# Splitting the first layer of a compression network into rounded parts, and moving its chain of steps

## The chip, the cores and the metric

The kernel runs on one core of one Trainium2 chip. The metric is the device time of one execution in microseconds (us). The time before is 964.91 us, the median of 3 runs from 964.79 to 965.11. Engines are named as in the profile: PE is TensorE's matmuls, PEld its weight loads, DVE is VectorE, ACT is ScalarE, POOL is GpSimd, SP is SyncE, which issues nearly all DMAs.

## The reference

Two transformer blocks run one after the other on 512 tokens of width 1024. The first block mixes four kinds of attention. The second block has sparse attention over compressed, selected and windowed keys and a gated MLP, then a SwiGLU feed-forward. What the change touches is the compression network of the second block, which turns overlapping blocks of 32 keys (and of 32 values) into one compressed key (value) each:

```python
def compress_tokens(t, pos_emb, w1, w2):      # t [B, 2 groups, 512, 64]
    chunks = t.reshape(B, G, n_chunks, CMP_STRIDE, dh)            # stride 16
    blocks = jnp.concatenate([chunks[:, :, i:i + n_cmp] for i in range(r)], axis=3)
    blocks = (blocks + pos_emb).reshape(B, G, n_cmp, CMP_BLOCK * dh)   # [.., 31, 2048]
    return jax.nn.gelu(blocks @ w1) @ w2      # w1 [2048, 256], w2 [256, 64]
...
    kc = compress_tokens(heads_kv(k_c), cmp_pos_k, cmp_w1_k, cmp_w2_k)
    vc = compress_tokens(heads_kv(v_c), cmp_pos_v, cmp_w1_v, cmp_w2_v)
```

`blocks @ w1` is done once for keys and once for values; each has 62 rows (31 blocks, 2 groups), 2048 terms and 256 columns.

## The kernel before

All large products are fp32 products made of three fp32r passes: both operands are split into a rounded high part and a residue, and high x high, high x residue and residue x high are summed in PSUM. A weight tile of 128 rows is a slot: its high part is written by ACT (L1859), its residue by POOL (L2756), into a ring of 6 slots, four products ahead of use. SP loads the raw weights two half chunks ahead and waits for POOL before it overwrites one (L1174).

The program is one list of steps, made by `make_timeline`; each engine walks that list and issues its own part of every step, in order. The second block's input product `in2` has five column chunks of 8 slots, and each slot is multiplied for four token tiles, so its 160 products (q0 to q159) are the clock of the plan. A product of chunk 1 is three passes of 512 columns, one of chunk 2 three passes of 384. Small steps are put ahead of a product by `PLAN`; `follows` and the `lags` hold a step back until what it needs has been issued. Steps due at one product are sorted by `rank`.

The steps around the change are these, in the order in which they stand before the change (the number is the product that they come ahead of):

- `w1_v` is loaded before the second half of the output product `out1`, `w1_k` after it; both are 2 MB on SP's queue (L1267). `out1` has 16 products of 12 passes, and is followed by `in2`.
- ev in2 0: chunk 0 is taken out of PSUM (after q31). gates (q38): ACT an exponential, DVE two instructions (L2539, L2540).
- qt cmp 0 to 3 (q41, q45, q49, q53): four PE transposes each into the bank TR (L1627), four DVE copies to `cmpT` (L2358, L2361).
- blocks (q55): DVE adds the position rows, eight instructions (L2510).
- ev in2 1 (after q63). qt q 0 to 3 (q64, q65, q67, q69): four PE transposes of the queries, two ACT instructions for the high part (L1925), two DVE instructions for the residue (L2350).
- hidden (q64, q65, q67, q69): `blocks @ w1`, eight of sixteen matmuls each, keys first, in plain fp32 (L1753). Then one ACT Gelu from PSUM (L2061).
- hid_t (q67, q72): two transposes into TR (L1762), DVE copies to `hidT` and `hidV`. cmpkv (q74): the second layer (L1770, L1773), then DVE (L2529 to L2534).
- qt slc 0 to 3 (q69, q71, q75, q79): two transposes into TR, one ACT (L1931), one DVE (L2365). CS 0 (q77) is the first score of the compressed keys (L1784).

There is one bank TR. Every step that transposes first waits until all earlier uses of TR have been read:

```python
            def wait_tr(step):
                if nth[step]:
                    pe.wait_ge(tr_out, nth[step])
```

Of the kernel before, what the change touches and what calls it, by code (L numbers as in the profile page):

```python
# [7 lines left out]
F32 = mybir.dt.float32  # L8
F32R = mybir.dt.float32r
# [147 lines left out]
def follows(step):  # L157
# [74 lines left out]
    if kind in ("gm_a", "gm_b", "gm", "gm_w"):  # L232
# [13 lines left out]
          ("hid_t", "hidden"): 26}  # L246
PLAN = {'lags': (3, 2, 3, 0, 3, 2, 0, 3, 2, 0, 1, 0, 2, 5, 0, 8, 0, 4, 3, 1, 0, 0, 2, 0, 1, 0, 1), 'norm_fox': (42, 11, 7, 5), 'logf': 63, 'C': (84, 4), 'fox': (83, 8, 3, 7, 10), 'norm_moba': (104, 8, 3, 21), 'moba': (130, 7, 6, 4, 11), 'qt_sb': (162, 3), 'sb': (174, 11, 3, 8, 12, 18, 3, 29), 'norm_swa': (196, 6, 4, 11), 'swa': (232, 5, 1, 5, 10), 'gates1': (234, 260), 'gx_out1': (237, -13), 'xt_out1': (256, 0), 'out1': (69,), 'qt_cmp': (41, 4), 'gates2': 38, 'blocks': 55, 'hidden': (64, 65, 67, 69), 'hid_t': (67, 72), 'cmpkv': 70, 'qt_q': (63, 2), 'qt_slc': (67, 4), 'qt_win': (105, 6), 'cmp': (77, 3, 3, 5, 6), 'slc': (88, 6, 2, 6, 10), 'win': (136, 6, 2, 6, 10), 'gelu': (135, 158), 'gm_a': (138, 4), 'gm_b': (146, 5), 'gm_w': (144, 13), 'gm': (162, 6), 'xt_out2': (182, 1), 'out2': (46, 43, 51, 45), 'pow_fox': (0, 1, 0, 0), 'pow_moba': (0, 0, 0, 0), 'pow_swa': (0, 2, 0, 2)}

def make_timeline(first, n_slots):  # L250
# [38 lines left out]
    def quarter(phase, c, n, t):  # L289
# [12 lines left out]
        "gx": 4.2, "xt": 4.4, "blocks": 5, "hidden": 6, "hid_t": 6.5, "gelu": 6, "cmpkv": 7, "gm_w": 8, "gm_a": 9, "gm": 10,  # L302
    }
# [90 lines left out]
    def out_product(phase, after, begun):  # L394

        hf = halves(phase)[1]
        for c in range(2):
            for n in range(KD):  # L400
# [178 lines left out]
def hybrid_two_block_kernel(nc, a, c, out):  # L579
# [20 lines left out]
    with ExitStack() as ctx:  # L600
# [62 lines left out]
        zv = at("zv", 151, [NT, 512])  # L663
        hidT = at("hidT", 151, [2, 2, 64])
        hidV = at("hidV", 152, [2, 2, P])
        hid_nat = at("hid_nat", 154, [2, 256])
        w1 = [at("w1_k", 159, [16, 256]), at("w1_v", 191, [16, 256])]

# [319 lines left out]
        def ones_and_v(name, h, j):  # L988
# [139 lines left out]
        def _(sp):  # L1128
# [129 lines left out]
            def load_w1(kv):  # L1258
                if kv:

# [40 lines left out]
            def load_gain(n, name, pre):  # L1301
# [16 lines left out]
                index["out1", 0, 0]: [lambda: load_gain(0, "norm_mix_pre_2", (xt_lo, nth["xt", "in1", 3, 1] + 1))],  # L1318
                index["out1", 1, 0]: [load_x_again, lambda: load_w1(1)],
                index["in2", 1, 0]: [lambda: load_w1(0)],  # L1320
                index["in2", 3, 0]: [load_bias2, lambda: load_gain(0, "norm_ffn_pre_2", (gx_done, nth["gx", "in2", 3, 1] + 1))],
# [34 lines left out]
        def _(pe):  # L1356
# [43 lines left out]
            for step in timeline:  # L1400
# [421 lines left out]
        def _(act):  # L1822
# [21 lines left out]
            for step in timeline:  # L1844
# [249 lines left out]
        def _(dve):  # L2094
# [29 lines left out]
            for step in timeline:  # L2124
# [372 lines left out]
                elif what == "blocks":  # L2497
# [3 lines left out]
                    for v in range(2):  # L2501
                        for g in range(2):
                            dve.memset(blocks[:, v, :, 32 * g + NCMP:32 * g + 32], 0.0)
                            src = cmpT[:, v, g, 0:480 + 32].rearrange("p (i u) -> p i u", u=16)
                            for hb in range(2):
# [4 lines left out]
                                last = dve.tensor_tensor(dst, s_, pp, ALU.add)  # L2510
                    last.then_inc(blk_done, 1)
# [309 lines left out]
```

## Time and profile before

| | |
|---|---|
| median of 3 runs | 964.91 us |
| profiled execution, its own time | 964.92 us |
| its span, first to last instruction | 962.7 us |
| outside the span | 2.2 us |
| PE busy | 946.2 us (98%) |
| DVE / ACT / POOL busy | 569.4 / 419.7 / 369.0 us |
| mean granted TensorE clock | 0.998 of 2.4 GHz |

Busy shares are averages over stages. A matmul's listed duration overlaps with the next one's, so the pace of a stream is read from starts, or from the busy time of a group divided by its count. Names lose their digits in the profile: `w_k` is `w1_k`, `nat` is `nat2`.

### The profile page before, as it was taken

To read this page: it belongs to the slowest core of one execution; us is meant where nothing else is said; L and a number is where in the kernel's file an instruction comes from. 1 tells how busy PE (TensorE), PEld (TensorE's weight loads), DVE (VectorE), ACT (ScalarE), POOL (GpSimd) and SP (SyncE) were. 2 spreads that over 40 slices of the span, in tenths; PEclk is the share of its full clock that TensorE was granted. 3 is DMA by queue.
4 is the path that set the end of the run, shared out by engine and by line. 5 is a ranking of instruction groups with operands and counts; after the bars stand their busy time and mean duration, and the time that the engine had idled before them with its cause. 6 is when DMAs were issued, how large, how long until landed. Compare 5 with 4: busy or idle time off the path is not lost.

```text
span 962.7 us, 14693 instructions
## 1 busy us (share of the span) xinstructions
PE 946.2 (98%) x5579; PEld 823.8 (86%) x5579; DVE 569.4 (59%) x1083; ACT 419.7 (44%) x730; POOL 369.0 (38%) x442
## 2 busy tenths in 40 slices
PE   9999999999999999999999999999999999999997
PEld 8878887878888898688888888888999999988886
DVE  2764445388554356384558743888899999711114
ACT  5334325265555263345464633544444444433332
POOL 5771551246435454122223036597000000366561
PEclk9999999999999999999999999999999999999999
DMA  7374243112144252231211112226322442122312
GB/s 234 120 199 99 66 143 99 45 44 66 44 147 160 70 175 66 76 122 45 72 62 65 45 44 89 74 69 213 116 89 89 128 136 88 46 88 91 124 47 88
DMA packets 74758, 93.44 MB, mean 97 GB/s; under 512 B 15332, under 2 KB 53777, under 8 KB 74688
## 3 DMA queue, kind: packets, MB, share of 16 engines
q1 hardware_dynamic: 74256, 91.91, 29.9%
q8 instruction: 45, 0.74, 0.3%
q10 hardware_dynamic: 432, 0.59, 0.2%
q14 instruction: 25, 0.20, 0.1%
HBM read 90.09 MB, written 7.12 MB: 101 GB/s over the span
## 4 chain that ended last, share of the span: by engine, by line
PE 90%; DVE 4%; ACT 2%; issue 2%; DMA 1%; POOL 0%; SPq 0%; DVEq 0%; POOLq 0%; ACTq 0%
PE psum L1360 52%; PE psum L1421 17%; PE psum L1701 6%; PE psum L1661 4%; PE psum L1676 3%; PE psum L1753 1%; PE psum L1487 1%; PE psum L1627 1%; PE psum L1729 1%; PE psum L1743 1%; PE psum L1714 1%; DMA RAW<-in_w_in_dram 1%; PE psum L1640 1%; PE psum L1799 0%; DVE R L2730 0%
## 5 line engine op out<-in xcount | busy, mean ns | idle before, releaser
L1360 PE MATMUL psum<-WR,XT 128*128 128x512 f32 (+3 forms) x1620 | 390.5, 387 | 1.0 <-ACT R L1031 0.7
L2756 POOL TENSOR_TENSOR WR<-RAW,WR 128x256 fp32r<-128x256 f32 (+3 forms) x320 | 259.9, 841 | 321.0 <-ACT WR L1859 320.9
L1360 PEld LDWEIGHTS psum<-WR,XT 128*128 128x128 f32 x1620 | 285.9, 188 | 51.5 <-issue 4.1
L2756 POOL TENSOR_TENSOR WR<-RAW_B,WR 128x256 fp32r<-128x256 f32 x88 | 71.6, 837 | 202.7 <-ACT WR L1859 202.7
L1859 ACT ACTIVATE WR<-RAW 128x512 fp32r<-128x512 f32 (+3 forms) x160 | 93.4, 603 | 83.5 <-PE psum L1360 69.4
L1360 PE MATMUL psum<-WR,TT 128*128 128x512 f32 x528 | 119.9, 389 | 0.0
L1360 PEld LDWEIGHTS psum<-WR,TT 128*128 128x128 f32 x528 | 99.0, 188 | 20.5
L2034 ACT ACTIVATE prob<-prob,st 128x512 f32<-128x512 f32 (+2 forms) x112 | 58.4, 545 | 92.6 <-DVE st L2418 83.5
L1701 PEld LDWEIGHTS psum<-ones_up,probT 128*128 128x128 f32 x536 | 70.7, 191 | 7.1 <-issue 1.3
L1701 PE MATMUL psum<-ones_up,probT 128*128 128x128 f32 x536 | 72.7, 275 | 0.1
L1421 PE MATMUL psum<-TT,WR 128*128 128x256 f32 x576 | 71.7, 283 | 0.0
L1421 PEld LDWEIGHTS psum<-TT,WR 128*128 128x128 f32 x576 | 70.3, 192 | 0.0
L1360 PE MATMUL psum<-XT,WR 128*128 128x512 f32 (+1 forms) x324 | 67.4, 367 | 0.0
L2613 DVE TENSOR_TENSOR TT<-actT,TT 128x512 fp32r<-128x512 f32 x22 | 17.6, 801 | 84.2 <-ACT TT L2090 84.1
L1360 PEld LDWEIGHTS psum<-XT,WR 128*128 128x128 f32 x324 | 56.2, 188 | 10.1 <-DVE XT L2241 0.2
L1859 ACT ACTIVATE WR<-RAW_B 128x512 fp32r<-128x512 f32 x44 | 27.2, 630 | 70.3 <-PE psum L1360 67.8
L2793 POOL TENSOR_TENSOR st<-st 128x8 f32<-128x8 f32 (+2 forms) x27 | 32.5, 1204 | 65.4 <-DVE st L2316 28.9
L1421 PE MATMUL psum<-XT,WR 128*128 128x256 f32 x432 | 54.1, 283 | 0.0
L1421 PEld LDWEIGHTS psum<-XT,WR 128*128 128x128 f32 x432 | 52.9, 192 | 0.1
L1676 PE MATMUL psum<-ident_sb,prob 128*128 128x128 f32 x268 | 43.1, 276 | 1.9 <-DVE probT L1096 1.2
L1096 ACT ACTIVATE probT<-psum 128x512 f32<-128x512 f32 (+2 forms) x52 | 25.2, 485 | 36.0 <-PE psum L1676 35.8
L2241 DVE TENSOR_TENSOR XT<-psum,XT 128x512 fp32r<-128x512 f32 x32 | 21.0, 687 | 30.0 <-ACT XT L1915 30.0
(292 smaller groups left out, 1254.0 us busy)
## 6 DMA issues: line engine op xcount, KB each, us to landing
RAW<-in_w_gate_up_dram SPq DMA_DIRECT2D x28, 512.0 KB, 5.0
RAW<-in_w_in_dram SPq DMA_DIRECT2D x13, 1024.0 KB, 5.2
RAW_B<-in_w_down_dram SPq DMA_DIRECT2D x11, 1024.0 KB, 5.0
RAW<-in_w_out_dram SPq DMA_DIRECT2D x8, 1024.0 KB, 5.3
RAW_B<-in_w_gate_up_dram SPq DMA_DIRECT2D x16, 512.0 KB, 6.0
RAW<-in_w_in_dram SPq DMA_DIRECT2D x13, 512.0 KB, 4.9
rep_scratch<-rows_scratch SPq DMA_DIRECT2D x12, 320.0 KB, 6.6
RAW<-in_w_in_dram SPq DMA_DIRECT2D x4, 768.0 KB, 4.3
```

The source lines that it names most:

```text
L1096: (eng.activation(dst, src, ACT.Copy) if eng is nc.scalar else eng.tensor_copy(dst, src)).then_inc(tr_out, 1)
L1360: last = pe.matmul(outp, stationary(x), moving(y), start=start and n == 0, stop=stop and n == 2)
L1421: last = pe.matmul(bank[:, 256 * m:256 * m + 256], w[:, k, y, P * m:P * m + P], x_[:, k, z, :], start=fresh and (k, m, y, z) == (0, 0, 0, ...
L1661: last = pe.matmul(bank[:, col:col + m * P], q_of(name, h)[:, P * i:P * i + P], k_of(name, h, x)[:, P * j:P * (j + m)], start=x == 0, stop ...
L1676: last = pe.transpose(TR[:, P * q:P * q + P], buf[:, P * q:P * q + P], ident[:, :])
L1701: last = pe.matmul(OB[:, P * i:P * i + P].rearrange("p (x n) -> p x n", x=2), probT[:, at_:at_ + P], ones_and_v(name, h, j + b), start=b = ...
L1859: act.activation(WR[:, s % RING, 0, 0:w], (DOWN_RAW if s >= first["down", 0] else RAW)[:, raw_half[g], q, 0:w], ACT.Copy).then_inc(w_hi, 1)
L2034: last = act.activation(buf[:, col:col + m * P], buf[:, col:col + m * P], ACT.Exp, bias=nm[:, sl + n:sl + n + 1], scale=-1.0)
L2241: dve.tensor_tensor(XT[:, 4 * hf:4 * hf + 4, 1, P * t:P * t + P], (MM[i] if kind_ == "mm" else XB[i]).rearrange("p (q n) -> p q n", q=4), ...
L2613: dve.tensor_tensor(AT[:, kt % 8, 1, :], actT[:, kt, :], AT[:, kt % 8, 0, :].bitcast(F32), ALU.subtract).then_inc(act_lo, 1)
L2756: last = pool.tensor_tensor(WR[:, s % RING, 1, lo:hi], raw[:, raw_half[g], q, lo:hi], WR[:, s % RING, 0, lo:hi].bitcast(F32), ALU.subtract)
L2793: pool.tensor_tensor(dst, src, half[:, 0:1].broadcast_to([P, n]) if n > 1 else half[:, 0:1], ALU.pow).then_inc(r_ready, 1)
```

## The change

The first layer is done in single fp32r passes, and its operands are split for that. `blocks` is copied rounded by ACT and its residue is made by DVE (steps `bp`, keys and values); both parts stand side by side as 128 stationary columns, so that one matmul gives 64 rows of high part and 64 rows of residue. Each of them is multiplied with the high part and with the residue of w1: 16 matmuls of 256 columns in each of the four hidden steps in place of 8 in plain fp32. The weights are split in 16 pairs of rows (steps `w1`): ACT writes the high part of a pair, 128 x 512, and DVE the residue in place. Pairs 0 to 5 come during `out1`, pairs 6 to 15 ahead of q14, 18, 37, 41, 44, 47, 57, 58, 59, 60. The two loads of w1 change places. After the matmuls ACT copies the residue rows, DVE adds the high rows, and then comes Gelu. The plan is moved: qt cmp to q36, 39, 42, 45, blocks to q48, bp to q53 and q56, hidden to q57, 59, 62, 65, hid_t to q62 and 68; cmpkv follows at q70 and qt slc 0 at q67. qt q, qt slc 1 to 3, gates and CS keep their places.

```diff
+OUT1_W1 = [(0, 4), (0, 6), (1, 0), (1, 1), (1, 2), (1, 3)]
     if kind == "hidden":
         kv, part = at
-        return [("hidden", kv, 0)] if part else [("hidden", 0, 1)] if kv else [("blocks",)]
+        out = [("w1", 4 * (2 * kv + part) + 3)] if kv or part else []
+        return out + ([("hidden", kv, 0)] if part else [("hidden", 0, 1)] if kv else [("blocks",), ("bp", 1)])
...
-PLAN = {'lags': (3, 2, 3, 0, 3, 2, 0, 3, 2, 0, 1, 0, 2, 5, 0, 8, 0, 4, 3, 1, 0, 0, 2, 0, 1, 0, 1), 'norm_fox': (42, 11, 7, 5), 'logf': 63, 'C': (84, 4), 'fox': (83, 8, 3, 7, 10), 'norm_moba': (104, 8, 3, 21), 'moba': (130, 7, 6, 4, 11), 'qt_sb': (162, 3), 'sb': (174, 11, 3, 8, 12, 18, 3, 29), 'norm_swa': (196, 6, 4, 11), 'swa': (232, 5, 1, 5, 10), 'gates1': (234, 260), 'gx_out1': (237, -13), 'xt_out1': (256, 0), 'out1': (69,), 'qt_cmp': (41, 4), 'gates2': 38, 'blocks': 55, 'hidden': (64, 65, 67, 69), 'hid_t': (67, 72), 'cmpkv': 70, 'qt_q': (63, 2), 'qt_slc': (67, 4), 'qt_win': (105, 6), 'cmp': (77, 3, 3, 5, 6), 'slc': (88, 6, 2, 6, 10), 'win': (136, 6, 2, 6, 10), 'gelu': (135, 158), 'gm_a': (138, 4), 'gm_b': (146, 5), 'gm_w': (144, 13), 'gm': (162, 6), 'xt_out2': (182, 1), 'out2': (46, 43, 51, 45), 'pow_fox': (0, 1, 0, 0), 'pow_moba': (0, 0, 0, 0), 'pow_swa': (0, 2, 0, 2)}
+PLAN = {'lags': (3, 2, 3, 0, 3, 2, 0, 3, 2, 0, 1, 0, 2, 5, 0, 8, 0, 4, 3, 1, 0, 0, 2, 0, 1, 0, 1), 'norm_fox': (42, 11, 7, 5), 'logf': 63, 'C': (84, 4), 'fox': (83, 8, 3, 7, 10), 'norm_moba': (104, 8, 3, 21), 'moba': (130, 7, 6, 4, 11), 'qt_sb': (162, 3), 'sb': (174, 11, 3, 8, 12, 18, 3, 29), 'norm_swa': (196, 6, 4, 11), 'swa': (232, 5, 1, 5, 10), 'gates1': (234, 260), 'gx_out1': (237, -13), 'xt_out1': (256, 0), 'out1': (69,), 'qt_cmp': (36, 3), 'gates2': 38, 'blocks': 48, 'w1': (14, 18, 37, 41, 44, 47, 57, 58, 59, 60), 'bp': (53, 56), 'hidden': (57, 59, 62, 65), 'hid_t': (62, 68), 'cmpkv': 70, 'qt_q': (63, 2), 'qt_slc': (67, 4), 'qt_win': (105, 6), 'cmp': (77, 3, 3, 5, 6), 'slc': (88, 6, 2, 6, 10), 'win': (136, 6, 2, 6, 10), 'gelu': (135, 158), 'gm_a': (138, 4), 'gm_b': (146, 5), 'gm_w': (144, 13), 'gm': (162, 6), 'xt_out2': (182, 1), 'out2': (46, 43, 51, 45), 'pow_fox': (0, 1, 0, 0), 'pow_moba': (0, 0, 0, 0), 'pow_swa': (0, 2, 0, 2)}
...
+                if phase == "out1" and (c, n) in OUT1_W1:
+                    tl.append(("w1", OUT1_W1.index((c, n))))
...
-                index["out1", 1, 0]: [load_x_again, lambda: load_w1(1)],
-                index["in2", 1, 0]: [lambda: load_w1(0)],
+                index["out1", 1, 0]: [load_x_again, lambda: load_w1(0)],
+                index["in2", 1, 0]: [lambda: load_w1(1)],
...
                     if part == 0:
                         wait_sc(step)
-                        pe.wait_ge(s_w1[kv], 16)
-                        pe.wait_ge(blk_done, 1)
+                        pe.wait_ge(blk_done, kv + 1)
+                    pe.wait_ge(w1_lo_done, 4 * (2 * kv + part) + 4)
                     for m in range(8 * part, 8 * part + 8):
-                        last = pe.matmul(SC[nth["hidden", kv, 0] % 2][0:64, 0:256], blocks[:, kv, m, :], w1[kv][:, m, :],
-                                         start=m == 0, stop=m == 15)
-                    if part:
-                        last.then_inc(sc_in, 1)
+                        for x, moving in enumerate((hi_of_w1(16 * kv + m), w1_lo[kv][:, m, :])):
+                            last = pe.matmul(SC[nth["hidden", kv, 0] % 2][:, 0:256], block_parts[kv][:, m, :, :].rearrange("p x n -> p (x n)"), moving,
+                                             start=(m, x) == (0, 0), stop=(m, x) == (15, 1))
+                    last.then_inc(sc_in if part else w1_used, 1)
...
+                elif what == "w1":
+                    pair = step[1]
+                    kv, m = divmod(2 * pair, 16)
+                    act.wait_ge(s_w1[kv], 16)
+                    if pair == 0:
+                        act.wait_ge(o_in, max(nth["O", "swa", 3, 1], nth["OS", 3]) + 1)
+                    if pair == 6:
+                        act.wait_ge(gx_done, nth["gx", "in2", 3, 1] + 1)
+                    if pair == 8:
+                        act.wait_ge(sq_done, nth["sq", "in2", 3] + 1)
+                    if pair in (12, 14):
+                        act.wait_ge(blk_done, pair // 2 - 5)
+                    act.activation(hi_of_pair(pair), w1[kv][:, m:m + 2, :], ACT.Copy).then_inc(w1_hi_done, 1)
+                elif what == "bp":
+                    v = step[1]
+                    act.wait_ge(blk_raw, v + 1)
+                    if v == 0:
+                        act.wait_ge(tr_in, nth["qt", "cmp", 3] + 1)
+                    act.activation(block_parts[v][:, :, 0, :], blocks[:, v, :, :], ACT.Copy).then_inc(blk_hi, 1)
                 elif what == "hidden" and step[2]:
                     kv = step[1]
                     act.wait_ge(sc_in, nth["hidden", kv, 0] + 1)
-                    if kv == 0:
-                        act.wait_ge(tr_in, nth["qt", "cmp", 3] + 1)
-                    act.activation(hid_nat[0:64, kv, :], SC[nth["hidden", kv, 0] % 2][0:64, 0:256], ACT.Gelu_apprx_tanh).then_inc(hid_act, 1)
+                    act.activation(hid_nat[0:64, kv, :], SC[nth["hidden", kv, 0] % 2][64:128, 0:256], ACT.Copy).then_inc(hid_low, 1)
+                    act.wait_ge(sc_out, nth["hidden", kv, 0] + 1)
+                    act.activation(hid_nat[0:64, kv, :], hid_nat[0:64, kv, :], ACT.Gelu_apprx_tanh).then_inc(hid_act, 1)
...
+                elif what == "bp":
+                    v = step[1]
+                    dve.wait_ge(blk_hi, v + 1)
+                    dve.tensor_tensor(block_parts[v][:, :, 1, :], blocks[:, v, :, :], block_parts[v][:, :, 0, :].bitcast(F32),
+                                      ALU.subtract).then_inc(blk_done, 1)
+                elif what == "w1":
+                    pair = step[1]
+                    kv, m = divmod(2 * pair, 16)
+                    dve.wait_ge(w1_hi_done, pair + 1)
+                    dve.tensor_tensor(w1_lo[kv][:, m:m + 2, :], w1[kv][:, m:m + 2, :], hi_of_pair(pair).bitcast(F32),
+                                      ALU.subtract).then_inc(w1_lo_done, 1)
                 elif what == "hidden" and step[2]:
-                    dve.wait_ge(hid_act, step[1] + 1)
-                    dve.sem_inc(sc_out, 1)
+                    kv = step[1]
+                    dve.wait_ge(hid_low, kv + 1)
+                    dve.tensor_tensor(hid_nat[0:64, kv, :], SC[nth["hidden", kv, 0] % 2][0:64, 0:256], hid_nat[0:64, kv, :],
+                                      ALU.add).then_inc(sc_out, 1)
```

## Rows read from the trace of the kernel before

**Rows 1.** The page, part 1: busy us (share of the span) xinstructions.

```profile
PE 946.2 (98%) x5579; PEld 823.8 (86%) x5579; DVE 569.4 (59%) x1083; ACT 419.7 (44%) x730; POOL 369.0 (38%) x442
```

**Rows 2.** Waits of PE over the span: us in total, times, longest.

```profile
PE psum L1784 <- DVE vbd L2534: 0.5, 1, 0.5
PE psum L1762 <- DVE kS_slc L2365: 0.5, 1, 0.5
```

**Rows 3.** PE's groups by line and shape: busy us, mean ns of one.

```profile
L1421 PE MATMUL psum<-TT,WR 128*128 128x256 f32 x576 | 71.7, 283 | 0.0
...
L1753 PE MATMUL psum<-w_k,blocks 128*64 128x256 f32 x32 | 7.3, 382 | 0.0
```

**Rows 4.** Timeline of PE, 325 to 420: start us, us, line, operation.

```profile
365.12 0.60 PE L1627 MATMUL psum<-ident_sb,cmp_nat 128*128 128x128 f32 x4
365.48 3.00 PE L1360 MATMUL psum<-WR,XT 128*128 128x512 f32 x12
...
375.08 7.78 PE L1360 MATMUL psum<-WR,XT 128*128 128x512 f32 x33
382.70 0.60 PE L1627 MATMUL psum<-ident_sb,nat 128*128 128x128 f32 x4
...
402.43 0.44 PE L1627 MATMUL psum<-ident_sb,k_nat 128*128 128x128 f32 x2
402.62 1.29 PE L1360 MATMUL psum<-WR,XT 128*128 128x384 f32 x6
403.87 0.44 PE L1627 MATMUL psum<-ident_sb,k_nat 128*128 128x128 f32 x2
...
405.32 0.33 PE L1762 MATMUL psum<-ident_sb,hid_nat 64*128 64x64 f32 x2 [0.47 <-DVE kS_slc L2365]
...
406.75 0.56 PE L1770 MATMUL psum<-hidT,w2k 128*128 128x64 f32 x4
...
410.57 1.05 PE L1784 MATMUL psum<-kcS,qS 128*128 128x64 f32 x8 [0.51 <-DVE vbd L2534]
```

**Rows 5.** Timeline of DVE, 320 to 372 and 372 to 420.

```profile
340.31 1.29 DVE L2163 TENSOR_TENSOR R<-R,gain 128x512 f32<-128x512 f32 x2
...
343.16 1.05 DVE L2163 TENSOR_TENSOR R<-R,gain 128x512 f32<-128x512 f32 x1
...
360.53 0.25 DVE L1031 TENSOR_SCALAR st<-psum,st 128x24 f32<-128x24 f32 x1
363.10 0.73 DVE L2539 TENSOR_SCALAR st<-st 128x96 f32<-128x96 f32 x1 [2.31 <-ACT st L2077]
...
367.12 0.43 DVE L2361 COPY cmpT<-psum 64x254 f32<-64x254 f32 x1
...
381.30 0.57 DVE L2510 TENSOR_TENSOR blocks<-cmpT,st 128x248 f32<-128x248 f32 x1
...
384.63 1.39 DVE L2350 SCALAR_TENSOR_TENSOR qS<-psum,qS 64x512 fp32r<-64x512 f32 x2 [0.98 <-ACT qS L1925]
...
405.69 0.89 DVE L2523 COPY hidV<-psum 128x128 f32<-128x128 f32 x4 [0.43 <-PE psum L1762]
408.38 0.48 DVE L2529 MEMSET vbd<- 128x512 f32 x1 [1.80 <-PE psum L1773]
```

**Rows 6.** Timeline of ACT, 320 to 372.

```profile
360.22 1.15 ACT L1859 ACTIVATE WR<-RAW 128x512 fp32r<-128x512 f32 x2
```

**Rows 7.** Timeline of SP's queue, 255 to 330 and 300 to 420.

```profile
281.33 0.44 SPq L1267 DMA_DIRECT2D w_v<-in_cmp_w_v_dram  x1
...
340.29 0.37 SPq L1267 DMA_DIRECT2D w_k<-in_cmp_w_k_dram  x1
```

**Rows 8.** DMA issues of the span: count, KB each, median us to landing.

```profile
w_v<-in_cmp_w_v_dram SPq DMA_DIRECT2D x1, 2048.0 KB, 14.5
w_k<-in_cmp_w_k_dram SPq DMA_DIRECT2D x1, 2048.0 KB, 9.9
```

**Rows 9.** Timeline of POOL, 320 to 420.

```profile
360.93 4.23 POOL L2756 TENSOR_TENSOR WR<-RAW,WR 128x256 fp32r<-128x256 f32 x6 [0.42 <-ACT WR L1859]
```

**Rows 10.** Windows: us, busy us of PE, PEld, DVE, ACT, POOL, granted clock, DMA.

```profile
382.70:410.60 27.90, 26.91 (x143) 19.06 (x141) 10.38 (x24) 10.73 (x20) 4.12 (x8) 1.00 0.25 83
...
955.00:962.70 7.70, 1.57 (x7) 0.95 (x6) 4.88 (x9) 1.38 (x4) 1.08 (x2) 0.74 0.50 185
```

More of the change, by code:

```diff
@@ L223, in follows @@
         kv, part = at
-        return [("hidden", kv, 0)] if part else [("hidden", 0, 1)] if kv else [("blocks",)]
+        out = [("w1", 4 * (2 * kv + part) + 3)] if kv or part else []
+        return out + ([("hidden", kv, 0)] if part else [("hidden", 0, 1)] if kv else [("blocks",), ("bp", 1)])
+    if kind == "w1":
+        pair = at[0]
+        return ([("w1", pair - 1)] if pair > 6 else []) + ([("bp", pair // 2 - 6)] if pair >= 12 else [])
+    if kind == "bp":
+        return [("bp", 0)] if at[0] else [("blocks",)]
     if kind == "hid_t":
@@ L301, in make_timeline @@
         "OS": 1.5, "CS_b": 1.5, "F": 2, "sp_b": 2.5, "S": 3, "Z": 3, "sp": 4, "qt": 4.5,
-        "gx": 4.2, "xt": 4.4, "blocks": 5, "hidden": 6, "hid_t": 6.5, "gelu": 6, "cmpkv": 7, "gm_w": 8, "gm_a": 9, "gm": 10,
+        "gx": 4.2, "xt": 4.4, "blocks": 5, "bp": 5.2, "w1": 5.5, "hidden": 6, "hid_t": 6.5, "gelu": 6, "cmpkv": 7, "gm_w": 8, "gm_a": 9, "gm": 10,
     }
@@ L461, in make_timeline @@
         on(PLAN["hidden"][n], ("hidden", n // 2, n % 2))
+    for n in range(2):
+        on(PLAN["bp"][n], ("bp", n))
+    for pair in range(6, 16):
+        on(PLAN["w1"][pair - 6], ("w1", pair))
     for n in range(2):
@@ L663, in hybrid_two_block_kernel @@
         zv = at("zv", 151, [NT, 512])
[L664 to L667, printed above, removed]
+        hid_nat = at("hid_nat", 136, [2, 256])
+        hidT = at("hidT", 138, [2, 2, 64])
+        hidV = at("hidV", 111.75, [2, 2, P])
+        block_parts = [at("block_parts_k", 151, [16, 2, 64], F32R), at("block_parts_v", 72, [16, 2, 64], F32R)]
+        w1_hi = [at("w1_hi_a", 139, [12, 256], F32R), at("w1_hi_b", 107.75, [4, 256], F32R), at("w1_hi_c", 128, [8, 256], F32R),
+                 at("w1_hi_d", 80, [8, 256], F32R)]
+        w1_lo = [at("w1_k_lo", 191, [16, 256], F32R), at("w1_v_lo", 159, [16, 256], F32R)]
+        w1 = [at("w1_k", 191, [16, 256]), at("w1_v", 159, [16, 256])]
         qS = at("qS", 175, [8, SEQ], F32R)
@@ L814, in hybrid_two_block_kernel @@
         s_w1 = [sem("w1_k_landed"), sem("w1_v_landed")]
+        w1_hi_done = sem("w1_hi_done")
+        w1_lo_done = sem("w1_lo_done")
+        w1_used = sem("first_half_of_hidden_done")
+        blk_raw = sem("blocks_with_position")
+        blk_hi = sem("blocks_hi")
+        hid_low = sem("hidden_low_rows_copied")
         s_small2 = sem("small2_landed")
@@ L997, in ones_and_v, with hi_of_w1, hi_of_pair @@
             return ones_up[:, 0:2 * at_].rearrange("p (x n) -> p x n", x=2)[:, :, 0:HD]
+        def hi_of_w1(n):
+            part, slot = ((0, 0), (0, 4), (0, 8), (1, 0), (2, 0), (2, 4), (3, 0), (3, 4))[n // 4]
+            return w1_hi[part][:, slot + n % 4, :]
+        def hi_of_pair(pair):
+            part, slot = ((0, 0), (0, 4), (0, 8), (1, 0), (2, 0), (2, 4), (3, 0), (3, 4))[pair // 2]
+            return w1_hi[part][:, slot + 2 * pair % 4:slot + 2 * pair % 4 + 2, :]
         def bias_of(name, h, i, m):
@@ L1258, in load_w1 @@
             def load_w1(kv):
-                if kv:
+                if not kv:
                     sp.wait_ge(tr_in, nth["F", 3, 2] + 1)
@@ L2510, in _ @@
                                 last = dve.tensor_tensor(dst, s_, pp, ALU.add)
-                    last.then_inc(blk_done, 1)
+                        last.then_inc(blk_raw, 1)
+                elif what == "bp":
[9 more added lines that the diff above has]
+                                      ALU.subtract).then_inc(w1_lo_done, 1)
                 elif what == "hidden" and step[2]:
-                    dve.wait_ge(hid_act, step[1] + 1)
-                    dve.sem_inc(sc_out, 1)
+                    kv = step[1]
+                    dve.wait_ge(hid_low, kv + 1)
+                    dve.tensor_tensor(hid_nat[0:64, kv, :], SC[nth["hidden", kv, 0] % 2][0:64, 0:256], hid_nat[0:64, kv, :],
+                                      ALU.add).then_inc(sc_out, 1)
                 elif what == "hid_t":
```

## The prediction, made before the result was known

> **What bounds the kernel now.** I read the page first. PE is busy 946.2 of 962.7 us [rows 1]: the time is the length of one instruction stream, and an edit is worth what it takes out of that stream or puts between its instructions. Then the waits of PE: they are short, and two of them, 0.5 us each, stand in the stretch that is changed [rows 2]. Then, by shape, what the removed matmuls cost and what the nearest shape to the new ones costs [rows 3]. Last the timelines of PE and DVE through the stretch [rows 4, 5]; there the reader should look at pairs, a step's transposes on PE and the end of its last DVE instruction, because the next user of TR can't start before that end. This distance I call the step's turn. It is free as long as PE has other work for that long.
>
> The turns are:
> - qt cmp: 365.12 to 367.55 (367.12 and 0.43), 2.43 us, of which four copies of 0.43 are DVE [rows 4, 5].
> - qt q: 382.70 to 386.02 (384.63 and 1.39), 3.32 us [rows 4, 5].
> - qt slc: slc 0 starts at 402.43, slc 1 at 403.87, hid_t 1 at 405.32 after a wait of 0.47 us: 1.45 us a turn [rows 4].
> - hid_t 1: 405.32 to 406.58 (405.69 and 0.89), 1.26 us [rows 4, 5].
>
> PE's own times are 0.69 us for a product of chunk 1 (375.08 to 382.70, eleven of them), 0.6 for one of chunk 2 (two from 402.62 to 403.87, 1.25 with a trace of waiting), 0.36 for four transposes (365.12 to 365.48), 0.2 for two [rows 4].
>
> **The matmuls.** The 64 plain-fp32 instructions cost 2 x 7.3 = 14.6 us. The new ones are 64 of 128x256 in fp32r; that shape costs 71.7 / 576 = 0.1245 us, so 8.0 us, 2.0 for each hidden step [rows 3]. Saved: 6.6 us. The new instructions were never traced with this stationary operand; the bounds are the row's own pace and one that wins only half as much, 11.3 us; I take the row, which has the same columns on both sides.
>
> **The weights' split.** ACT and DVE get 16 pairs. During out1 and the first chunk of in2 they have room and nothing of PE hangs on them before q57. The loads swap places but not sizes: the first is issued at 281.33 and landed 14.5 us later, 295.8, well ahead of out1's fifth product; the second at 340.29 plus 9.9 is 350.2, ahead of q37 at about 362 [rows 7, 8]. ACT's new waits (for DVE's bp, for the hidden sums) hold up the high parts of weights behind them, and with them POOL's residues and SP's next loads; these are four products ahead, about 2.8 us for each slot, and I cost that at nothing. If that cover were gone, ACT's longest wait, from about 381 to the second hidden step's end at about 385, 4 us, would be PE's.
>
> **qt cmp comes sooner.** q36 starts at 365.12 - 5 x 0.69 = 361.67. Its source is out of PSUM at 360.78 (360.53 and 0.25) [rows 5], so it is not stalled. But the turns now stand three products apart, 0.36 + 3 x 0.69 = 2.43 us, and DVE has more to do between them. After cmp 0 (out at 361.67 + 2.43 = 364.10) DVE does pair 8, whose high part ACT has ready (its queue is free at 361.4, rows 6 being the last instructions ahead of it [rows 6]), then the two gate instructions, then cmp 1. A subtract of 128x512 took 0.65 us at 340.31 and 1.05 at 343.16; the gate instruction 0.73 [rows 5], while POOL ran without a break from 360.93 to 365.16 [rows 9]. With 0.65 + 2 x 0.73 + 4 x 0.43 cmp 1 is out at 367.93. PE wants TR for cmp 2 at 361.67 + 6 x 0.69 + 2 x 0.36 = 366.53: it waits 1.4 us. Bounds: 1.8 with the longer subtract, 0.4 if the gate instructions took a quarter of a microsecond as the 24-wide one did [rows 5]. I take 1.4, since POOL's work stays where it is.
>
> From there DVE is the chain: pair 9, cmp 2 (out 370.4, PE there at 370.4, no wait), pair 10, cmp 3 (out 372.85), pair 11 (373.5), blocks. blocks took from 375.08 - 0.36 + 2.43 = 377.15 to 381.87 (381.30 and 0.57), 4.7 us [rows 4, 5], so it ends at 378.2; the first bp subtract, 128x1024, is twice the pair's, 1.3 us (2.1 with the longer one): 379.5. PE reaches hidden 0 at 370.4 + 0.36 + 12 x 0.69 = 379.04 and waits 0.45 us (0 to 1.3). Three hidden steps of 2.0, hid_t 0 of 0.26 and seven products lie between that and qt q 0: 379.5 + 6.26 + 4.83 = 390.6. Gelu's longer path (copy, add, Gelu) has two hidden steps and three products to hide in.
>
> **Where the cover goes.** Before, the hidden steps stood between the transposes of q: qt q 0, hidden, one product, qt q 1, hidden, and so on; 3.6 us of matmuls hid each turn of 3.32. Now one hidden step is left there and qt q hasn't moved. From qt q 0 as zero:
> - q 1 wants TR after 0.36 + 0.6 and gets it at 3.35: 2.4 us of wait.
> - slc 0 comes after 0.36 + 2.0 (the last hidden) + 1.2: at 6.9, no wait.
> - q 2 stands right behind slc 0: a turn of 1.45 against 0.2, 1.2 us of wait, at 8.35.
> - hid_t 1 wants TR after 0.96, the turn of q 2 takes 3.35: 2.4 us, at 11.7.
> - q 3 is held by hid_t 1's turn: 0.4 us, at 13.0.
> - slc 1 is held by q 3's turn, behind cmpkv (some 1.3 us on PE, at most 1.6, 406.75 to 408.38): 0.5 us, at 16.35.
> - slc 1's own read stands on DVE behind cmpkv's, 408.38 to 410.57 or 2.2 us [rows 4, 5]; slc 2 comes at 19.0, 0.1 us late. CS 0 follows 0.2 + 1.2 later, at 20.4; cmpkv is out by then, so its old wait of 0.5 is gone, as is hid_t 1's [rows 2].
>
> CS 0 then starts at 390.6 + 20.4 = 411.0, against 410.57 before [rows 4]: +0.4 us. Added term by term, the waits made are 1.4 + 0.45 + 7.0 = 8.85, what is saved is 6.6 + 1.0 = 7.6: +1.2. The two ways differ by what starts lose when PE changes from one kind of instruction to another, and I take the middle, +0.8. Behind CS 0 the plan is as before. So the profiled 964.92 becomes 965.7, and the median, 964.91, stands at the same place.
>
> **A lock between two engines.** The trace shows a subtract of one shape at 0.65 and at 1.05 us [rows 5]. The Trainium skill (SBUF — State Buffer, section SBUF: two separate sides) says that a VectorE instruction with two SBUF inputs and a GpSimd instruction take a shared pair of ports as an exclusive lock for a whole instruction, so the loser is fully blocked. By that rule every new subtract can hold up POOL or be held up; the sum would move by what the second rival below prices.
>
> **Rivals.** *All turns stay hidden (faster).* If PE met no new wait, what is left is 6.6 + 1.0 saved: 957.3. For it speaks that before PE waits hardly at all [rows 2]; against it that the same bank with little work in between already made the wait of 0.47 at hid_t 1 [rows 4], and that I know of no second buffer.
>
> *DVE and POOL collide in the chain from cmp 0 to bp (slower).* If pairs 8 to 11 take 1.05 in place of 0.65 and bp 2.1 in place of 1.3, that is 4 x 0.4 + 0.8 = 2.4 us more, all in front of hidden 0, whose wait decides: 968.1. It passes what can be told from no change once 1.2 us of this comes. For it: POOL's unbroken run [rows 9]. Against: later POOL has gaps, and only pair 8 and the gates fall into that run.
>
> *The clock falls (slower).* Three waits of 2.4 us come within 12. In the last 7.7 us PE is busy for 1.57 and the mean granted clock is 0.74, so part of it ran at 1.2 GHz; through the stretch itself it is 1.00 [rows 10]. At 1.2 GHz the parts of the new path that PE paces (3.56, 2.8, 1.4) would double: up to 7.8 us, 973; with the whole kernel's other work at 2.4 GHz. The new stretch keeps PE busy for more than half, far from the tail's fifth, so I give it little. The Trainium skill (TensorE: Matmul & The Clock Gate, Part 1) has the lower level follow idle time of the array; the tail agrees.
>
> **How the numbers follow.** About 0.2%, 1.9 us, is what a measurement here can tell from no change. The forecast, waits that eat the saving, has 0.60: 963.0 to 967, its terms' bounds (cmp -1.0 to +0.4, hidden -0.45 to +0.8, the matmuls' pace). All hidden has 0.13, the collision 0.23, the clock 0.04. The forecast lets 0.02 out below and 0.01 above, the collision leaves 0.03 within: faster 0.13 + 0.02 = 0.15, same 0.57 + 0.03 = 0.60, slower 0.01 + 0.20 + 0.04 = 0.25. The range leaves out the hidden case and the clock, 0.17: 962.6 to 968.6.
>
> **What would show it.** The new matmuls at some 0.125 us; PE waiting at qt q 1 and hid_t 1 for L2350 (some 2.4 us each), at q 2 for L2365 (1.2), at qt cmp 2 for the copies of `cmpT` (1.4), at hidden 0 for bp (0.5); CS 0 near 411 from the same origin; no PE wait in out1; clock 1.00. I am wrong if PE's new waits sum to much less than 8 us, or if the weights' high parts come late on ACT and PE waits at its products.

## The result

The changed kernel takes 967.13 us (median of 7 executions, 966.16 to 968.90), the kernel before 964.87 (7 executions beside them). The ratio is 1.0025, 95% interval 1.0015 to 1.0035: 2.3 us slower. The forecast was 965.7, the range 962.6 to 968.6; its likeliest case was a change within 0.2%, and the interval lies across that line. The profiled execution took 967.53 us, 965.3 of them in the span.

The page, part 1, of the changed kernel, and the waits of PE in the stretch of the change, 325 to 420 (us in total, times, longest):

```profile
PE 942.6 (98%) x5579; PEld 825.6 (86%) x5579; DVE 584.5 (61%) x1103; ACT 430.7 (45%) x750; POOL 373.6 (39%) x442
```

```profile
PE psum L1795 <- DVE qS L2405: 2.3, 1, 2.3
PE psum L1660 <- DVE qS L2405: 2.3, 1, 2.3
PE psum L1660 <- DVE cmpT L2416: 1.2, 1, 1.2
PE psum L1660 <- DVE kS_slc L2420: 1.0, 1, 1.0
...
PE psum L1660 <- DVE hidV L2593: 0.2, 1, 0.2
```

PE has 3.6 us less to do than in [rows 1] and the span is 2.6 us longer, so 6.2 us of PE's idle time are new. The two old waits of [rows 2] are gone. The new ones are the steps in which a transpose finds the bank TR unread: qt q 1 and hid_t 1 behind the residue of qt q (L2405), qt cmp 2 behind the copies to `cmpT`, qt q 2 behind the read of qt slc 0.

The timeline of PE answers to [rows 4]: L1660 are the transposes, L1787 hidden, L1795 hid_t, L1817 CS 0. The bracket is the idle time ahead of the instruction and what ended it.

```profile
367.91 0.66 PE L1660 MATMUL psum<-ident_sb,cmp_nat 128*128 128x128 f32 x4 [1.18 <-DVE cmpT L2416]
...
379.61 0.28 PE L1787 MATMUL psum<-w_k_lo,block_parts_k 128*128 128x256 f32 x1
379.73 0.28 PE L1787 MATMUL psum<-w_hi_a,block_parts_k 128*128 128x256 f32 x1
...
390.53 0.60 PE L1660 MATMUL psum<-ident_sb,nat 128*128 128x128 f32 x4
390.88 0.77 PE L1393 MATMUL psum<-WR,XT 128*128 128x384 f32 x3
393.91 0.66 PE L1660 MATMUL psum<-ident_sb,nat 128*128 128x128 f32 x4 [2.25 <-DVE qS L2405]
...
397.01 0.41 PE L1787 MATMUL psum<-w_hi_d,block_parts_v 128*128 128x256 f32 x1
397.23 0.41 PE L1787 MATMUL psum<-w_v_lo,block_parts_v 128*128 128x256 f32 x1
...
400.26 0.66 PE L1660 MATMUL psum<-ident_sb,nat 128*128 128x128 f32 x4 [1.00 <-DVE kS_slc L2420]
...
403.70 0.34 PE L1795 MATMUL psum<-ident_sb,hid_nat 64*128 64x64 f32 x2 [2.26 <-DVE qS L2405]
...
405.01 1.08 PE L1660 MATMUL psum<-ident_sb,nat 128*128 128x128 f32 x4 [0.25 <-DVE hidV L2593]
405.75 1.31 PE L1393 MATMUL psum<-WR,XT 128*128 128x384 f32 x3
...
413.21 0.97 PE L1817 MATMUL psum<-kcS,qS 128*128 128x64 f32 x8
```

Read the starts. qt cmp 2 waits for the copies of `cmpT`, as was forecast. qt q 0 is at 390.53 (forecast 390.6), CS 0 at 413.21 (forecast 411.0, before 410.57). CS 0 is 2.64 us late and the span 2.6 us longer: all that the change costs lies ahead of CS 0. The forecast misses CS 0 by 2.2 us. To see where they arise, look at the last hidden step: its matmuls start 0.21 to 0.22 us apart at 397 and 0.12 apart at 379.6, and three 128x384 matmuls take 1.31 us at 405.75 and 0.77 at 390.88. The same work runs at about half its pace. Windows of the same trace show why (us, busy us of PE, PEld, DVE, ACT, POOL, then the granted clock and DMA):

```profile
390.50:393.90 3.40, 1.16 (x8) 0.80 (x6) 2.13 (x3) 1.93 (x4) 0.92 (x2) 1.00 0.00 0
393.90:397.40 3.50, 3.49 (x20) 3.49 (x21) 1.38 (x2) 1.18 (x2) 0.22 (x1) 0.64 0.00 0
400.30:403.70 3.40, 1.14 (x7) 0.82 (x7) 1.38 (x2) 1.70 (x3) 0.92 (x2) 1.00 0.99 337
405.00:409.00 4.00, 3.99 (x20) 3.99 (x21) 1.38 (x2) 1.18 (x2) 0.00 (x0) 0.57 1.01 329
```

In the two stretches with a wait of 2.25 us PE is busy for 1.16 of 3.40 us and 1.14 of 3.40. Behind each, the mean granted clock is 0.64 and 0.57: part of the work runs at the level of 1.2 GHz. In [rows 10] the same part of the plan ran at 1.00.

### The profile page after: what moved, and what is told of

Same layout as the page of the kernel before. It is cut to its first block, busy times and chain, and to the rows that moved or that the text cites. A ratio compares the mean times of both kernels' runs of the same rounds, so it can differ in the third digit from the quotient of the medians.

```text
span 965.3 us, 14737 instructions
## 1 busy us (share of the span) xinstructions
PE 942.6 (98%) x5579; PEld 825.6 (86%) x5579; DVE 584.5 (61%) x1103; ACT 430.7 (45%) x750; POOL 373.6 (39%) x442
## 4 chain that ended last, share of the span: by engine, by line
PE 91%; DVE 4%; ACT 2%; issue 2%; DMA 1%; POOL 0%; SPq 0%; DVEq 0%; POOLq 0%; ACTq 0%
PE psum L1393 52%; PE psum L1454 17%; PE psum L1734 6%; PE psum L1694 4%; PE psum L1709 3%; PE psum L1660 1%; PE psum L1520 1%; PE psum L1762 1%; PE psum L1787 1%; PE psum L1776 1%; PE psum L1747 1%; DMA RAW<-in_w_in_dram 1%; PE psum L1673 1%; PE psum L1832 0%; DVE R L2800 0%
## 5 line engine op out<-in xcount | busy, mean ns | idle before, releaser
L2826 POOL TENSOR_TENSOR WR<-RAW,WR 128x256 fp32r<-128x256 f32 (+3 forms) x320 | 264.5, 855 | 319.0 <-ACT WR L1892 318.9
L2473 DVE CUSTOM_DVE_ANT_0 prob<-psum,bias_t 128x512 f32<-128x512 f32 (+1 forms) x64 | 29.8, 484 | 13.6 <-PE psum L1694 13.4
```

Of the source, the lines that this page charges most:

```text
L2473: last = dve.tensor_tensor_reduce(buf[:, col:col + m * P], SC[nth[step] % 2][:, col:col + m * P], bias_of(name, h, i, m), 1.0, 3e38, ALU.a ...
L2826: last = pool.tensor_tensor(WR[:, s % RING, 1, lo:hi], raw[:, raw_half[g], q, lo:hi], WR[:, s % RING, 0, lo:hi].bitcast(F32), ALU.subtract)
```

## The experiments

Two theories after the result. A: the sum of the prediction holds (+0.8 us: the steps in their new places wait for the one bank and for DVE's chain, and that gives back what the matmuls save), and the clock falling behind the new waits adds the rest. B: something else in the chain (the collision of DVE and POOL, or DVE's queue as such) adds it. Each kernel was timed over five rounds with the kernel before beside it (964.85 to 964.89 in each set).

**A second bank for qt q.** The bank OB is free in this stretch. qt q 1 to 3 are transposed into it, and each transpose waits only for the last use of its own bank.

```diff
+        tr_steps = [o for o in timeline if kind(o) == "tr"]
+        def in_ob(step):
+            return step[:2] == ("qt", "q") and step[2] > 0
+        def tr_bank(step):
+            return OB if in_ob(step) else TR
...
-                if nth[step]:
-                    pe.wait_ge(tr_out, nth[step])
+                earlier = [o for o in tr_steps if nth[o] < nth[step] and in_ob(o) == in_ob(step)]
+                if earlier:
+                    pe.wait_ge(tr_out, nth[earlier[-1]] + 1)
+                elif nth[step]:
+                    pe.wait_ge(o_out, o_total1)
...
-                        last = pe.transpose(TR[:, P * q:P * q + P], src, ident[:, :])
+                        last = pe.transpose(tr_bank(step)[:, P * q:P * q + P], src, ident[:, :])
```

> The changed kernel, with qt q 1 to 3 transposed into the bank OB, which nothing else uses at that time, so that they no longer wait for the turn before; order and work are the same. My theory (the q turns lost their cover): PE's waits at qt q 1 (2.25 us), qt q 2 (1.0) and hid_t 1 (2.26) nearly vanish, some 1.2 us comes back at qt q 3 because VectorE reads the turns one after the other; 4 to 4.5 us less than the changed kernel, about 962, and the granted clock back at 0.998. Rival 1 (VectorE's and ScalarE's work is the bound, not the bank): the waits move to the next step that needs the reads, the time stays within 1 us of the changed kernel's. Rival 2 (the collisions of VectorE and GpSimd ahead of hidden 0 decide): no gain beyond 1 us.

Measured: 961.53 us (961.25 to 963.93, 7 executions), ratio 0.9969 [0.9958, 0.9980]. Its timeline of PE:

```profile
391.87 0.60 PE L1673 MATMUL psum<-ident_sb,nat 128*128 128x128 f32 x4
...
396.05 0.66 PE L1673 MATMUL psum<-ident_sb,nat 128*128 128x128 f32 x4 [0.41 <-DVE qS L2418]
...
397.88 0.34 PE L1808 MATMUL psum<-ident_sb,hid_nat 64*128 64x64 f32 x2 [0.65 <-DVE kS_slc L2433]
...
399.93 0.66 PE L1673 MATMUL psum<-ident_sb,nat 128*128 128x128 f32 x4 [0.99 <-DVE qS L2418]
...
407.31 0.86 PE L1830 MATMUL psum<-kcS,qS 128*128 128x64 f32 x7
```

qt q 1 starts without a wait, and CS 0 is 5.9 us sooner than in the changed kernel (407.31 against 413.21). No window between 388 and 412 has a clock under 1.00 here, so the 5.6 us between the medians are the bank and the clock together; the next kernel parts them. This version beats both kernels.

**The waits filled with work.** The changed kernel, with unneeded 128x512 matmuls into OB ahead of the three long waits: the waits stay as long, but PE is not idle in them.

```diff
+            def fill(n):
+                for _ in range(n):
+                    pe.matmul(OB[:, 0:512], tri[:, 0:P], tri[:, 0:512], start=True, stop=True)
...
+                    fill({("q", 1): 9, ("q", 2): 4}.get((name, t), 0))
                     wait_tr(step)
...
+                    fill(9 if kv else 0)
                     wait_tr(step)
```

> The changed kernel, with matmuls of 128x512 that nothing reads put on TensorE ahead of the waits of qt q 1 (9), qt q 2 (4) and hid_t 1 (9); 9 take about 2.0 us, less than the 2.25 that is waited. If the falls of the granted clock after these waits cost time of their own, the clock stays near 0.998, the eighth hidden instructions run at 0.12 us throughout, and the time is 966.2 in each run in place of 966.2 to 968.9. Rival: the clock has another cause or costs nothing: same clock, same spread, 967.1 or a little more for the added work.

Measured: 965.72 us (965.53 to 965.94, 11 executions), ratio 1.0009 [1.0000, 1.0018]. Windows and timeline of PE in it:

```profile
390.00:400.00 10.00, 9.37 (x58) 7.79 (x57) 4.50 (x8) 4.83 (x10) 1.15 (x2) 1.00 0.24 72
400.00:412.00 12.00, 11.10 (x68) 9.34 (x66) 6.48 (x17) 5.09 (x10) 2.91 (x6) 1.00 0.70 247
```

```profile
402.69 0.33 PE L1801 MATMUL psum<-ident_sb,hid_nat 64*128 64x64 f32 x2 [0.17 <-DVE qS L2411]
...
411.38 0.97 PE L1823 MATMUL psum<-kcS,qS 128*128 128x64 f32 x8
```

A wait is left behind each fill (0.17 us at qt q 1, 0.46 at qt q 2, 0.17 at hid_t 1), so the added matmuls delay nothing themselves. With more work on PE the kernel is 1.4 us faster and its spread falls from 2.7 us to 0.4. The granted clock is 1.00 throughout, CS 0 is at 411.38, and the whole differs from before by +0.87 us: theory A's sum (+0.8). The clock's share of the result is then 967.13 - 965.72 = 1.4 us, and the second bank's own is 965.72 - 961.53 = 4.2 us: it gives back what the one bank took from the matmuls' saving.

**The moved places alone.** The kernel before with the changed kernel's places of qt cmp, blocks, hidden and hid_t; the matmuls stay plain fp32. (The single passes in the old places were not tried: there the rounded weights would lie where chunk 1 of in2 is written out after q63.)

```diff
-'qt_cmp': (41, 4)
+'qt_cmp': (36, 3)
...
-'blocks': 55, 'hidden': (64, 65, 67, 69), 'hid_t': (67, 72)
+'blocks': 48, 'hidden': (57, 59, 62, 65), 'hid_t': (62, 68)
```

> The kernel before, with only the places of qt cmp, blocks, hidden and hid_t moved as in the change; plain fp32 matmuls, no splits. My theory (the plan makes the waits): the same waits at qt q 1, qt q 2 and hid_t 1, half a microsecond to one at qt cmp 2, and nothing saved: CS 0 some 5.7 us later than before, 970.5. Rival (the splits' load on VectorE and ScalarE makes the waits): no such waits, 964 to 965.

Measured: 975.25 us (974.64 to 975.97, 4 executions), ratio 1.0108 [1.0094, 1.0121], 4.7 us over what was expected. The waits at qt q 1, qt q 2 and hid_t 1 were as expected (2.25, 1.00, 2.26 us), and the 0.5 to 1 us expected at qt cmp 2 did not come, so the miss lies in what PE does between the waits. To settle it, the same kernel was run with the waits filled as above:

> The kernel before with the moved steps alone (975.3), and 9, 4 and 9 unneeded 128x512 matmuls of PE ahead of the waits of q 1, q 2 and hid_t 1. If the 4.7 us by which that kernel missed its sum are the granted clock, the clock stays near 1.00 through 390 to 425, the last hidden step takes 3.7 in place of 5.35, and the time is about 970.5. If they are something else (DVE or transfers later on), it stays near 975.

Measured: 971.13 us (971.03 to 971.24, 5 executions), ratio 1.0064 [1.0052, 1.0077]. The last hidden step and CS 0 on PE, without the fill and with it:

```profile
398.75 5.35 PE L1753 MATMUL psum<-w_v,blocks 128*64 128x256 f32 x16
...
421.69 0.97 PE L1784 MATMUL psum<-kcS,qS 128*128 128x64 f32 x8
```

```profile
398.55 3.67 PE L1758 MATMUL psum<-w_v,blocks 128*64 128x256 f32 x16
...
416.80 0.97 PE L1790 MATMUL psum<-kcS,qS 128*128 128x64 f32 x8
```

4.1 of the 4.7 us were the clock; the other 0.6, and what was expected at qt cmp 2, are not accounted for. Free of the clock, the moved places alone cost 971.13 - 964.87 = 6.3 us, with the matmuls as they were. The two filled kernels also price the single passes free of it: 971.13 - 965.72 = 5.4 us, which agrees with the forecast's 6.6 less the 1.2 that PE waits at qt cmp 2 only with the new work on DVE.

**The order instead of the bank.** One number: hidden (1,0) two products later, between qt q 0 and qt q 1, where a hidden step stood before.

```diff
-'hidden': (57, 59, 62, 65)
+'hidden': (57, 59, 64, 65)
```

> The changed kernel with one number of its plan other: hidden (1,0) comes two products later, so that it stands between qt q 0 and qt q 1 as before the change. If the new waits are PE meeting a bank that DVE has not read out yet, its 2.0 us fit into q 1's wait of 2.25: that wait falls to about 0.3, the others (1.0 at q 2, 2.3 at hid_t 1) stay, CS 0 comes near 411.3 in place of 413.2, and the time is 966.2 - 1.9, about 964.3, with the clock falling once less often. If DVE's own work sets q 1's end (its queue, not the order of PE's steps), the wait moves and the time stays near 967.

Measured: median 964.78 us, ratio 1.0007 [0.9998, 1.0015]. The 11 executions fall in two groups, 964.30 to 964.78 (six, clock 0.996 to 0.998) and 966.54 to 966.88 (five, 0.994). Waits of PE in a profiled execution of the second group, and the windows of the wait at hid_t 1 and behind it:

```profile
PE psum L1795 <- DVE qS L2405: 2.3, 1, 2.3
PE psum L1660 <- DVE kS_slc L2420: 1.4, 1, 1.4
PE psum L1660 <- DVE cmpT L2416: 1.2, 1, 1.2
...
PE psum L1660 <- DVE qS L2405: 0.4, 1, 0.4
```

```profile
397.80:401.10 3.30, 1.11 (x7) 0.79 (x7) 1.36 (x2) 1.70 (x3) 0.85 (x2) 0.84 1.03 338
401.10:405.00 3.90, 3.83 (x15) 3.49 (x16) 0.90 (x5) 1.18 (x2) 0.28 (x1) 0.50 0.98 335
```

The wait at qt q 1 fell from 2.25 to 0.4 us as theory A has it, qt q 2's grew by 0.4: the last hidden step now ran at full pace, and ACT reads slc 0 only behind the Gelu that follows that step. The better group is 1.4 to 1.9 us below the best executions of the changed kernel (966.2). With one wait of 2.3 us left, and one of 1.4 ahead of it, the clock still fell in five of 11 executions.

**The gates later.** DVE's two gate instructions, 1.5 us, stand between qt cmp 0 and 1 on DVE. They were moved to q61.

```diff
-'gates2': 38
+'gates2': 61
```

> The changed kernel, with the gates (one ScalarE and two VectorE instructions) moved from q38 to q61, out of the turns of qt cmp. My theory (VectorE has 2.1 us of other work between cmp 0 and cmp 1): PE's wait of 1.18 us at qt cmp 2 goes and hidden 0 does not wait in its place, since VectorE reaches bp 1.5 us sooner: 1.2 us less than the changed kernel. Rival (the turn of qt cmp is too long by itself at a spacing of three): the wait stays at 0.5 or more. Rival 2: it moves to hidden 0, and the time is the same.

Measured: 968.01 us (966.61 to 970.61, 7 executions), ratio 1.0033 [1.0023, 1.0044]: the expected gain is not there. Two rows of PE's timeline, one of ACT's and one of DVE's, and two windows:

```profile
390.44 0.66 PE L1660 MATMUL psum<-ident_sb,nat 128*128 128x128 f32 x4 [0.37 <-DVE hidT L2589]
...
399.58 0.66 PE L1660 MATMUL psum<-ident_sb,nat 128*128 128x128 f32 x4 [1.83 <-DVE kS_slc L2420]
```

```profile
396.88 1.28 ACT L2116 ACT_TABLE_LOAD   x1
```

```profile
399.10 0.42 DVE L2420 SCALAR_TENSOR_TENSOR kS_slc<-psum,kS_slc 128x256 fp32r<-128x256 f32 x1 [1.40 <-ACT kS_slc L1964]
```

```profile
390.40:393.87 3.47, 1.18 (x7) 0.87 (x8) 2.67 (x4) 1.71 (x3) 0.92 (x2) 1.00 0.00 0
393.87:397.30 3.43, 3.43 (x26) 3.30 (x26) 1.39 (x3) 1.99 (x4) 0.22 (x1) 1.00 0.00 0
```

The wait of 1.2 us at qt cmp 2 went. 0.29 came back at qt cmp 3, 0.30 at hidden 0, 0.37 at qt q 0, where DVE's gates now stand ahead of `hidT`, and 0.83 more at qt q 2. There ACT was late and not DVE, which waited 1.40 us for it: the exponential of the gates now stands between the two Gelu, and ACT loads a table again for the second, 1.28 us. About half of the 0.83 is not the gates' at all: with the last hidden step at full pace qt q 2 waits 1.40 us without them too, as in the kernel above. In this execution the clock stayed at 1.00 behind the first wait of 2.25 us (the windows) and fell only behind the second.

**qt cmp in two banks.** The version with the second bank for qt q, and qt cmp 1 and 3 in that bank as well; then the same with the gates at q61; then the same with the gates left and the subtracts of pairs 10 and 11 moved behind blocks.

```diff
-            return step[:2] == ("qt", "q") and step[2] > 0
+            return step[:2] == ("qt", "q") and step[2] > 0 or step[:2] == ("qt", "cmp") and step[2] % 2 == 1
...
-'gates2': 38
+'gates2': 61
...
-'w1': (14, 18, 37, 41, 44, 47, 57, 58, 59, 60)
+'w1': (14, 18, 37, 41, 53, 54, 57, 58, 59, 60)
```

> As the kernel with a second bank for qt q 1 to 3, and qt cmp 1 and 3 in that bank too; the gates stay at q38. If DVE's chain (pair 8, gates, copies, blocks, bp) sets hidden 0, the wait of 1.2 us at cmp 2 goes and comes back as about 1.2 at hidden 0: the time stays at 961.5. If the one bank alone made the wait at cmp 2, it is saved: 960.3.

> The version with a second bank for qt q 1 to 3 (961.5), with qt cmp 1 and 3 in that bank too and the two gate instructions moved from q38 to q61. With the 1.5 us of the gates off DVE's chain ahead of hidden 0 and no one-bank turn there, the 1.2 us of cmp 2 are saved: about 960.4. If the gates only come back as a wait behind q61 (0.4 at q 0 and 0.8 at slc 0, as when they alone were moved), it is 961.5 again.

> As the kernel with two banks for qt q and qt cmp (962.14; 960.8 to 961.2 in its executions with a clock of 0.998 or more), with the subtracts of pairs 10 and 11 moved from q44 and q47 to q53 and q54, behind blocks. If DVE's chain sets hidden 0, it is 2 x 0.69 shorter, the wait of 1.29 us there goes, and the time is about 959.8 where the clock holds. If blocks wait for something else (POOL's subtracts beside them, or ACT's bp parts), the wait stays and so does the time.

Measured: two banks alone 962.14 us (960.84 to 963.72, 6 executions), ratio 0.9970 [0.9958, 0.9982]; with the gates later 961.25 (961.02 to 963.67, 5), 0.9966 [0.9954, 0.9979]; with the pairs later 961.42 (960.00 to 962.80, 6), 0.9964 [0.9951, 0.9976]. The executions with a clock of 0.998 or more compare best: 960.84 to 961.21, 961.02 to 961.42, and 960.00 to 960.19. The first matmul of hidden 0 in the three, in that order, and for the first DVE's residue of the keys (bp), which that matmul needs:

```profile
379.10 0.36 PE L1800 MATMUL psum<-w_hi_a,block_parts_k 128*128 128x256 f32 x1 [1.29 <-issue]
```

```profile
377.80 1.20 DVE L2584 TENSOR_TENSOR block_parts_k<-blocks,block_parts_k 128x1024 fp32r<-128x1024 f32 x1
```

```profile
379.06 0.36 PE L1800 MATMUL psum<-w_hi_a,block_parts_k 128*128 128x256 f32 x1 [0.87 <-issue]
```

```profile
378.12 0.36 PE L1800 MATMUL psum<-w_hi_a,block_parts_k 128*128 128x256 f32 x1 [0.16 <-issue]
```

In the first the wait at qt cmp 2 is gone and stands at hidden 0, as large. The bracket names no releaser, but bp ends at 379.00, 0.1 us ahead: DVE's chain from qt cmp 0 to bp is the limit there, not the bank. In the third 1.4 us less on that chain takes the wait away. In the second the 1.5 us of the gates bring 0.4, and 0.36 of that is waited at qt q 0. Its timelines of DVE and of POOL say where the rest went:

```profile
364.25 0.70 DVE L2591 TENSOR_TENSOR w_v_lo<-w_v,w_hi_c 128x512 fp32r<-128x512 f32 x1
...
366.76 1.25 DVE L2591 TENSOR_TENSOR w_v_lo<-w_v,w_hi_c 128x512 fp32r<-128x512 f32 x1
```

```profile
366.73 1.87 POOL L2839 TENSOR_TENSOR WR<-RAW,WR 128x256 fp32r<-128x256 f32 x2 [0.48 <-ACT WR L1905]
```

Pair 9's subtract begins within 0.03 us of POOL's and takes 1.25 us in place of 0.70; the next pair's took 0.90, and two of blocks' instructions 1.37 where they take 1.08 in the first: together some 1.0 of the 1.1 us that are missing. It fits the collision of the second rival: each of these overlaps with POOL in time, and pair 9's subtract in the first kernel, which does not, took 0.69. In the changed kernel pairs 8 to 11 took 0.69 each.

That the clock falls differs from one execution to the next of one program. In the profiled execution of the two banks alone it fell too, behind a stretch in which PE was busy for 2.35 of 4.00 us:

```profile
396.00:400.00 4.00, 2.35 (x13) 1.65 (x12) 2.58 (x7) 2.19 (x5) 1.14 (x2) 0.88 1.02 347
400.00:404.00 4.00, 4.00 (x18) 4.00 (x17) 1.53 (x4) 1.18 (x2) 0.00 (x0) 0.50 0.98 343
```

## Why the prediction was right, and which term was off

The direction of each step was right, and so was the sum as long as the clock held. What failed is the size of one term, the clock's: it was put at nothing in the sum and had a chance of 0.04 as a rival. That the median still lies in the range is in part luck: the range reaches up to 968.6 for the collision, which did not come, and the clock's fall, which the range left out, cost 1.4 us in the median; one of the seven executions took 968.90.

- *The matmuls.* Forecast 0.1245 us each and 6.6 us saved. They start 0.12 us apart at full clock, and the two filled kernels give 5.4 us beside the 1.2 at qt cmp 2. Held.
- *The weights' split.* Forecast at nothing on PE. PE does not wait for it in out1, and on the path it shows only through DVE's chain. Held.
- *qt cmp 2 and hidden 0.* Forecast 1.4 and 0.45 us of wait; measured 1.18, and hidden 0 starts at 379.41, 0.1 us behind the end of bp, where 379.04 without a wait and 379.5 with it were worked out. The two are one limit: DVE's chain up to bp. With the bank's wait removed 1.29 us stood at hidden 0, so the forecast was right to add the chain up on DVE, and a second bank at that place brings next to nothing while the chain is as long.
- *The lost cover between qt q 0 and CS 0.* Forecast 2.4, 1.2, 2.4 and 0.4 us; measured 2.25, 1.00, 2.26 and 0.25. The 1.00 at qt q 2 holds only because the last hidden step was slow; at full pace it is 1.40, 0.2 above the forecast, since the Gelu's longer path, put down as hidden, then stands on ACT ahead of slc 0's read. That the lost cover makes these waits is shown by the second bank, which brings 4.2 us beside the clock's 1.4, and by one hidden step put back between qt q 0 and 1, which takes 1.9 us off that wait. The waits forecast at slc 1 and slc 2, 0.6 together, did not show as such in the profiled execution, where the slower pace gave DVE time; in the filled one slc 1 waited 0.4 (forecast 0.5).
- *All turns hidden, 957.3.* The prediction knew of no second buffer; the bank OB was free and it overlooked it. With two banks and a shorter chain on DVE the kernel reaches 960.0, the waits left at qt q 2, hid_t 1 and qt q 3 being 0.4, 0.7 and 1.0 us.
- *DVE and POOL collide, 968.1.* Not what made this result: a pair's subtract took 0.69 us, blocks 4.7 in all and bp 1.21, as the sum had it. But moving the gates was enough to bring on what looks like it. The rows that the prediction read as a subtract at 0.65 and 1.05 us (L2163) are a multiplication by the gain, of the same shape and also of two operands in SBUF.
- *The clock.* The forecast argued that the stretch keeps PE busy for more than half of the time, far from the tail of [rows 10]. As a mean that was so (16.90 of 22.67 us from qt q 0 to CS 0). But the mean hid single pieces with 1.16 and 1.14 of 3.40 us busy, and the clock fell behind these; so the step that failed is the comparison of a mean with the tail. With the waits filled the term is gone (+0.87 us in all, forecast +0.8); without the fill it is 0.4 to 3.2 us from execution to execution, 1.4 in the median, far below the rival's bound of 7.8 because only parts of two stretches ran at the lower level. The rule cited from the Trainium skill (TensorE: Matmul & The Clock Gate, Part 1), that the lower level follows idle time of the array, agrees with this case: each fall seen in the stretch comes in or behind waits of PE, and with the waits filled none is seen (1.00 throughout).

What stays open: why one execution's clock falls and the next one's does not, with the same program, and why, with the gates later, it fell behind one wait of 2.25 us and not behind the other.

## What to carry to other kernels

When a change moves PE's work or makes it shorter, ask what that work was hiding where it stood: here the moved places cost 6.3 us, because the matmuls had covered the read-out of the one PSUM bank that the transposes share, and the faster matmuls brought back 5.4. Only with a second bank, worth 4.2 us, was the whole a clear gain. The second bank without the faster matmuls was not measured. A wait that goes at one step is saved only if the next step on the same chain is not bound by the same engine; add the chain up on the engine that is late. Price each new idle gap of PE twice, by its length and by what runs behind it, since the work behind two waits of 2.25 us ran in part at half its pace.

## What was not expected of the hardware

Unneeded matmuls put into such waits made the changed kernel 1.4 us faster and the moved places alone 4.1 us faster, although PE did more. An exponential moved between two Gelu made ACT load a table again, 1.28 us.
